# Order of copying expert weights, making low one-hots and gathered dots in the two expert layers of one kernel

## The edit

`NEXT_PAIR` takes the place of `PAIR_OF`: the first pair whose Gelu comes after the group. For a group behind an odd tile it is one more than `PAIR_OF`, for one in the middle of a pair it is that pair itself, so the copy now stands ahead of that pair's Gelu and takes that pair too, and `weigh` ends before it. On ScalarE `rest_hots(n + 1)` stands ahead of `keep_weights(n)`. On VectorE a mid-pair group's `one_hots(n + 1)` and `weigh(n)` come one multiply earlier. Groups behind the eleventh are two tiles later and the few groups stand behind every second tile: 53, ..., 80, 85, 87, 90, ..., 102, 105, 107, ..., 119. The few tokens' turn is behind tile 83 instead of 81. The items ahead of group 0 are 30, 33 and 35, and from tile 48 on `taken_at` goes from 34 to 96.

```diff
--- before.py
+++ after.py
@@ -2224,9 +2224,11 @@
     PLAIN_GROUPS, FEW_GROUPS = (DENSE - EXTRA) // GROUP, EXTRA // FEW_GROUP
     NGROUPS = PLAIN_GROUPS + FEW_GROUPS
     KEYS_TURNED = 50
-    WEIGHTS_AT = [53 + 5 * n // 2 for n in range(NGROUPS)]
-    PAIR_OF = [tile // 2 for tile in WEIGHTS_AT]
-    FEW_TURNED_BEHIND, FEW_TURNED = 11, WEIGHTS_AT[11] + 1
+    FEW_TURNED_BEHIND = 11
+    WEIGHTS_AT = [53 + 5 * n // 2 + 2 * (n > FEW_TURNED_BEHIND) for n in range(PLAIN_GROUPS)]
+    WEIGHTS_AT += [WEIGHTS_AT[-1] + 2 * n + 3 for n in range(FEW_GROUPS)]
+    NEXT_PAIR = [(tile + 1) // 2 for tile in WEIGHTS_AT]
+    FEW_TURNED = WEIGHTS_AT[FEW_TURNED_BEHIND] + 3
     TURN_BANKS = (0, 1, 4, 5)
     LOW, HIGH = slice(0, GATHERED), slice(GATHERED, P)
     LATE = DENSE - P
@@ -2510,7 +2512,7 @@
 
     def behind(n):
 
-        return 2 * PAIR_OF[n] + 2
+        return 2 * NEXT_PAIR[n]
 
     def weigh(dve, n):
 
@@ -2533,7 +2535,7 @@
 
     def groups_before(f):
 
-        return sum(pair < f for pair in PAIR_OF[0:PLAIN_GROUPS])
+        return sum(pair <= f for pair in NEXT_PAIR[0:PLAIN_GROUPS])
 
     MULTIPLIED = [f for f in range(NKEYS // 2) if groups_before(f)]
 
@@ -2548,9 +2550,9 @@
 
     def taken_at(tile):
 
-        return min(38 + (tile - 48) * (DOTS - 38) // (121 - 48), DOTS + max(0, tile - 121) // 2)
-
-    TAKEN, LAST_TAKE = (34, 38, 40), 123
+        return min(34 + (tile - 48) * (DOTS - 34) // (121 - 48), DOTS + max(0, tile - 121) // 2)
+
+    TAKEN, LAST_TAKE = (30, 33, 35), 123
     EXPS_AT, FEW_AT = (11, 23), 35
     ACTS_AT, ACTS = 58, (slice(0, 48), slice(48, SHARED))
     FEW_MULTIPLIED, FEW_KEPT = 8, 13
@@ -2777,14 +2779,14 @@
                 nc.scalar.activation(acts_few[FEW, :], acts_few[FEW, :], ACT.Gelu).then_inc(exps_done, 1)
             if f == ACTS_AT:
                 acts_of(ACTS[0])
-            if f == PAIR_OF[0] - 1:
+            if f == NEXT_PAIR[0] - 2:
                 act.wait_ge(moved, MOVED)
                 rest_hots(act, 0)
-            if f in PAIR_OF:
-                n = PAIR_OF.index(f)
-                keep_weights(act, n)
+            if f + 1 in NEXT_PAIR:
+                n = NEXT_PAIR.index(f + 1)
                 if n + 1 < NGROUPS:
                     rest_hots(act, n + 1)
+                keep_weights(act, n)
             if f >= NKEYS // 2 - 2:
                 if f == NKEYS // 2 - 2:
                     act.wait_ge(weighed, PLAIN_GROUPS)
@@ -3051,7 +3053,7 @@
                 take(taken_at(2 * pair))
 
         for n in range(NGROUPS):
-            multiply_until(PAIR_OF[n])
+            multiply_until(NEXT_PAIR[n] - 1)
             if n + 1 < NGROUPS:
                 one_hots(dve, n + 1)
             if n < PLAIN_GROUPS:
```

## The program it belongs to

```python
u = u_tab[expert]
act = jax.nn.gelu(jnp.einsum('thkd,td->thk', u, xc).astype(jnp.float32), approximate=False)
w = (g * act).astype(xc.dtype)
return jnp.einsum('thk,thkd->td', w, v_tab[expert])
```

## The kernel as it stood

| | us |
|---|---|
| median of 3 runs (1957.99 to 1958.91) | 1958.63 |
| the profiled execution | 1954.54 |
| its span, first to last instruction | 1952.5 |
| TensorE (PE) busy | 1889.9 (97%) |
| VectorE (DVE) busy | 1596.9 (82%) |
| ScalarE (ACT) busy | 968.0 (50%) |

### Its profile

The page is one execution under the profiler, slowest core; times in us unless marked ns, Lnnn a source line. Parts: engine busy times, 40 slices in busy tenths (PEclk is TensorE's granted clock), DMA queues, the critical chain, the costliest instruction groups (busy, mean ns, idle before and its releaser), DMA issues. The chain is left out here.

```text
span 1952.5 us, 33523 instructions
## 1 busy us (share of the span) xinstructions
PE 1889.9 (97%) x11716; PEld 1687.5 (86%) x11716; DVE 1596.9 (82%) x3038; ACT 968.0 (50%) x1898; POOL 412.7 (21%) x348
## 2 busy tenths in 40 slices
PE   8999999999999999999999999999999999999998
PEld 7888887878999989987888788899999899877886
DVE  6899886876999777678888877779987776888887
ACT  6557644555311544355555566541135444555555
POOL 0000000000134433322323100003443342323320
PEclk9999999999999999999999999999999999999999
DMA  6544334515599999999999863359999899999995
GB/s 260 223 172 189 124 109 137 181 66 189 213 408 409 407 345 340 384 331 330 337 348 343 291 193 119 97 184 355 407 409 380 324 362 348 333 338 340 338 345 186
DMA packets 140841, 546.57 MB, mean 280 GB/s; under 512 B 14620, under 2 KB 14748, under 8 KB 138048
## 3 DMA queue, kind: packets, MB, share of 16 engines
q1 hardware_dynamic: 93760, 376.33, 53.4%
q0 software_dynamic: 46976, 168.91, 22.9%
HBM read 543.02 MB, written 1.05 MB: 279 GB/s over the span
## 5 line engine op out<-in xcount | busy, mean ns | idle before, releaser
L2652 PE MATMUL bank<-h_dense,wbuf 128*128 128x160 f32 x4096 | 577.1, 301 | 7.1 <-DMA wbuf<-in_peer_u 6.2
L2652 PEld LDWEIGHTS bank<-h_dense,wbuf 128*128 128x128 f32 x4096 | 560.4, 190 | 12.8 <-issue 7.2
L2805 ACT ACTIVATE tile_hi<-wbuf 128x1024 fp32r<-128x1024 f32 x248 | 261.3, 1056 | 239.2 <-DMA wbuf<-in_peer_v 228.0
L3080 DVE TENSOR_TENSOR tile_lo<-wbuf,tile_hi 128x1024 fp32r<-128x1024 f32 x256 | 307.9, 1221 | 70.9 <-ACT tile_hi L2805 70.4
L2414 POOL DMA_INDIRECT e_gbuf<-in_peer_v,e_row_at x128 | 173.7, 1357 | 399.4 <-DVE x_tok L2438 365.5
L2414 POOL DMA_INDIRECT e_gbuf<-in_peer_rows,e_row_at x128 | 152.7, 1193 | 302.3 <-DVE e_dots L2432 180.3
L2683 PE MATMUL bank<-tile_hi,w_parts 128*128 128x512 f32 x512 | 202.3, 395 | 5.5 <-DVE tile_lo L3080 4.4
L2684 PE MATMUL bank<-tile_lo,w_parts 128*128 128x512 f32 x512 | 199.6, 390 | 0.0
L352 PE MATMUL bank<-tile_hi,w_parts 128*128 128x512 f32 x512 | 199.4, 389 | 0.0
L350 PE MATMUL bank<-tile_hi,w_parts 128*128 128x512 f32 x512 | 199.4, 389 | 0.0
L351 PE MATMUL bank<-tile_lo,w_parts 128*128 128x512 f32 x512 | 199.3, 389 | 0.0
(11 more groups left out here) (426 smaller groups left out, 3695.9 us busy)
## 6 DMA issues: line engine op xcount, KB each, us to landing
wbuf<-in_peer_u SPq DMA_DIRECT2D x128, 1024.0 KB, 10.1
wbuf<-in_peer_v SPq DMA_DIRECT2D x256, 512.0 KB, 6.3
wbuf<-in_w_in SPq DMA_DIRECT2D x16, 2048.0 KB, 7.3
wbuf<-in_peer_q SPq DMA_DIRECT2D x32, 512.0 KB, 4.0
wbuf<-in_hyb_in SPq DMA_DIRECT2D x16, 512.0 KB, 4.2
wbuf<-in_mla_uq SPq DMA_DIRECT2D x9, 512.0 KB, 3.6
wbuf<-in_mla_in SPq DMA_DIRECT2D x8, 528.0 KB, 4.5
wbuf<-in_w_v SPq DMA_DIRECT2D x2, 2048.0 KB, 7.2
```

What stands on the lines that cost most here:

```text
L2652: last = nc.tensor.matmul(bank[:, j // 2 % 2, j % 2 * S + EXTRA:j % 2 * S + DENSE], deep[:, slot, k * P:(k + 1) * P], h_dense[:, k, PLAIN] ...
L2805: nc.scalar.activation(tile_hi[:, slot, 0:D], ring[:, slot, 0:D], ACT.Copy).then_inc(hi_done, 1)
L3080: nc.vector.tensor_tensor(tile_lo[:, slot, 0:D], ring[:, slot, 0:D], tile_hi[:, slot, 0:D].bitcast(F32), ALU.subtract).then_inc(lo_done, 1)
```

## A guess before measuring

TensorE, busy 97% of the span, was taken to bound the kernel. The chain's +21.0 us less 6.0 for DMA gave +15.0, added to the median of 1958.63: 1973.6 us, range 1965 to 1983.

## Timing with the edit

| | before | after |
|---|---|---|
| median of 5 runs each | 1958.63 us (1954.13 to 1962.79) | 1976.05 us (1971.43 to 1980.70) |
| profiled execution, span | 1954.54, 1952.5 | 1980.70, 1978.6 |
| U stage, first U tile to first V matmul, layer 1 / 2 | 321.0 / 322.9 | 332.1 / 331.8 |
| VectorE, weigh(0) to weigh(19), layer 1 / 2 | 132.5 / 133.7 | 147.1 / 146.4 |

The account below looks back on a forecast made before the run.

Parts of the forecast that it names:

- The chain: U stages: VectorE's product waits for ScalarE's low one-hots and copy, which wait for VectorE's keys; +21.0 us over both layers.
- The window: VectorE's stretch from weigh(0) to weigh(19) in a layer, forecast at 147.9 us where it was 132.5 in the first layer.
- a wait: VectorE's idle time at each of 18 products, 2.25 us, about 0.9 for the 19th; sum 41.4 us.
- the small gaps: Other idle time of VectorE between weigh(0) and weigh(19), put at some 1.2 us.
- The waits that go: TensorE's waits for low one-hots (6.0 us a layer), few tokens' turn (1.88 a layer), second layer's W(0) (1.49) end.
- The DMA term: Ahead of tile 50, five later gathers (2.6 MB) relieve full DMA queues, so TensorE waits less for U tiles; -6.0 us.
- number 2: Rival: chain as forecast, but no DMA relief as gathers come in bursts; +21.0, 1980 us; chance 0.14.
- The point of decision: From W(0) to W(20), the chain rather than TensorE (133 us) sets the pace from 1.1 us a wait.
- Rival 1: VectorE's idle per product is small, TensorE sets the pace and the change is faster; 1934 us; chance 0.05.
- The clock: TensorE's granted clock may fall after waits of some 2 us, about ten times a layer; counted as nothing.
- Rival 4: TensorE's clock falls after every wait, twice in five tiles, 4 to 23 us on top; about 1987 us; chance 0.05.
- theory C: Experiments' rival explanation: TensorE's clock, which falls behind its waits, costs the time; windows show it at 0.95 to 0.96.

Follow-up runs that it names:

- e1: Changed kernel with ScalarE's copy of the weights put back ahead of the next group's low one-hots; 1938.59 us, ratio 0.9912 to the kernel before.
- e2: Kernel before with only ScalarE's order changed, the next group's low one-hots ahead of the copy; 1992.08 us, ratio 1.0186 to the kernel before.
- e5: Changed kernel with half of ScalarE's low one-hots left out in plain groups, same number of matmuls; 1937.67 us, ratio 0.9910 to the kernel before.
- e3: Changed kernel with VectorE's key one-hots made one group earlier, right behind a product, ScalarE's order kept; 1931.44 us, ratio 0.9880 to the kernel before.
- e9: e3 with five items fewer ahead of group 0 (25, 28, 30) and the few tokens' Gelu at pair 37; 1926.47 us, ratio 0.9860 to before.
- e8: e3 with ten items fewer ahead of group 0 (20, 23, 25) and the few tokens' Gelu at pair 38; 1948.55 us, ratio 0.9975 to before.

## Afterwards

### Why the prediction was right, and where it was not

The forecast was 1973.6 us (1965 to 1983), slower; it is 1976.05. By its steps:

- **The chain, +21.0 us: right.** From W(0) at 644.91 to W(20) at 798.86 it is 153.95 us, and 1463.20 to 1617.20 is 154.0; the forecast was 154.0. The window was put at 147.9 and is 147.1 and 146.4. Inside it two small misses cancel: a wait was put at 2.25 us and is 2.17 in the mean (the sum at 41.4 and is 39.9, as the copy was priced at one mean length), and the small gaps at 1.2 and are 2.4. The stretch of 3.5 us from W(0) to weigh(0) is 3.55 by the first lines of both (644.91, 648.46). e1 and e2 show that this order is the cause, e5 and e3 that its length and its closing through the keys are. TensorE's waits at the weight matmuls, put at some 20 us a layer, are 13.9 and 17.6.
- **The waits that go: right.** No weight matmul waits for low one-hots any more, W(0) of the second layer does not wait, and the few tokens' turn waits at most 0.2 instead of 1.88 us. With the copy first, the change makes the kernel faster by 17 us (e1).
- **The DMA term, -6.0 us: wrong in size.** I took 6.0 of 0 to 7.4, "near the upper end, because the deferred bytes exceed the loss in each layer". To the turn it is 0.1 and 0.8 us less, 0.9 together. The step that failed is that five gathers asked for later are 2.6 MB less ahead of the turn. They are not. By the turn of the first layer POOL had issued 46 gathers before and 42 after, some 24.1 and 22.0 MB, and 21.56 and 21.43 MB had come through the queue (21.41 and 21.02 in the second layer): before, some 2.5 MB still stood in it, and the change took away from that backlog (median landing of the few tokens' rows 17.0 us, after 13.6), not from what passes ahead of the turn. Only once the queue runs empty do bytes go: 18.89 MB in e9, 16.27 in e8, with the turn 2.3 and 4.4 us sooner than in the kernel after. Of the rivals, number 2 was right on this term, though for another reason than its bursts; its sum, +21, is nearer to the U stages (+20.0) than the forecast's +15. The medians' +17.4, known to some 5 us either way, lies between the two, so that the total came within 2.5 us of the forecast is partly luck: the time by itself does not tell them apart, the traces do.
- **The point of decision, 1.1 us a wait: nearly right.** TensorE's own time from W(0) to W(20), put at 133 us, is 132.8 in e3 (645.00 to 777.79), where it waits for nothing. In e5, at 0.99 us a wait, the same stretch is still 135.5, so the point lies somewhat lower, and no run sits on it. Rival 1's 1934 us for a chain that is hidden is what e1 (1938.6) and e3 (1931.4) give; its condition was not met by the change.
- **The clock: a fall came, and cost nothing, as counted.** Windows of 8.26 us from two weight matmuls of the kernel after, behind waits of 2.73 us and 1.54 us:

```profile
680.44:688.70 8.26, 8.26 (x58) 8.26 (x59) 5.97 (x12) 3.41 (x11) 2.52 (x2) 0.79 0.86 326
664.74:673.00 8.26, 8.26 (x78) 8.22 (x79) 5.93 (x11) 3.32 (x11) 2.38 (x2) 1.00 0.93 335
```

  Behind the wait of 2.73 us the granted clock is 0.79 in the mean, between the levels of 1.2 and 2.4 GHz, and 58 matmuls run where 78 do behind the other wait. W(0) to W(20) is still as forecast without it, as TensorE would else have waited that much longer for VectorE. The two layers show the same: TensorE is busy 4.4 us longer in the first layer's window than in the second's (granted clock 0.95 and 0.98), waits 3.7 us less at the weight matmuls, and W(0) to W(20) takes as long. Rival 4, a fall after every wait with time on top, and theory C are thus out. The Trainium skill, "TensorE: Matmul & The Clock Gate", section "Part 1: The HAM clock gate", has sustained activity lift the clock and idleness lower it. The two windows agree in direction; how short a wait can be followed by a fall is told here by the rows alone (2.73 us, and 1.88 in the earlier trace rows).

### What to carry to other kernels

Before swapping two instructions on one engine, write down what each waits for and what the producer's engine does next: if the producer's next step is to wait for the second of the two, the swap turns overlap into a loop, whose length (here 2.2 us, 18 times a layer) is what to compare with the slack of the bound engine. A producer made one step earlier opens such a loop where the order must stay. A transfer asked for later relieves a shared queue only by the bytes that then do not pass before the deadline, so count those that the trace moved up to it, not those asked for.

### What the runs showed of the hardware

**Two full queues shared packet for packet.** The DMA view of the kernel before, 605 to 620 us:

```profile
q1 hardware_dynamic: 817, 3.15, 52.8%
q0 software_dynamic: 817, 3.00, 50.0%
```

And the kernel after, the same stretch:

```profile
q1 hardware_dynamic: 822, 3.17, 53.1%
q0 software_dynamic: 815, 2.97, 49.6%
```

Of 410 GB/s the tile loads get about 210 (3.15 MB in 15 us) and the gathers 200, with six gathers issued in the stretch or with five. That is why the pairs keep their 4.95 us: two U tiles are 1.05 MB, 5.0 us at 210 GB/s. The Trainium skill, "DMA: Bandwidth & Descriptors", section "Queues, rings and completion order", says that each DMA engine takes turns between the queues that have work, packet by packet; the counts agree, and by that rule the -6.0 would have been near 0 for as long as gathers are queued up to the turn.

**A small transfer is as late as the queue it stands in.** In e8 the last of four small moves is waited for until 715.95, 11.2 us after the first was issued, behind gathers in the same queue. Each took 7.6 to 9.6 us to land; the same four moves took 2.8 to 4.0 us in the first layer of the kernel after.
